# Own keys and gates in float32 from the loaded weights, a new order of the first pieces, a shorter warm-up

### What is the reference?

```python
def mlstm_mixer(xn, state, w_in, b_gate, g_out, w_out):
    p = (xn @ w_in).astype(jnp.float32)          # xn = rmsnorm(x, g_mix)
    q, k, v, o, gi, gf = jnp.split(p, [...], axis=-1)
    gates = soft_cap(jnp.concatenate([gi, gf], axis=-1) + b_gate)
    ig = gates[..., :H_A]
    lf = jax.nn.log_sigmoid(gates[..., H_A:])
    # chunked scan with running-max stabiliser: state C, n, m
    final, h = lax.scan(mlstm_chunk, state, xs)
    ...
```

### Which lines change?

The own keys (32 products) and the gates are now float32 products of the weights as loaded and of the own tokens times the gain (`full`, written by VectorE), in place of fp32r products of split weights and split tokens, whose parts were added afterwards. GpSimd copies the gate columns into a small tile, with gaps of zeros, so that both gates come from one group of products (36 weight columns). For q = 0 to 2 the own keys and gates go before `first_keys`, for q = 3 after it. The transfers of the start begin with the own tokens. ScalarE and VectorE copy the keys of chunk 0 out before other work; the sum of squares of the own tokens is multiplied after the first third of `prior_keys(1)`; ScalarE squares prior chunk 0 later; the warm-up has 8 products instead of 11.

```diff
-WARM_UP = 11
+WARM_UP = 8
...
-            for q in range(N_WK):
+            def first_chunk(q):
                 sync.dma_start(raw[:, 0, 2 * q * P:2 * (q + 1) * P], prior_t[0][:, 2 * q * P:2 * (q + 1) * P])\
                     .then_inc(loaded[0] if q == 0 else t0_loaded[q], 16)
+
+            for q in range(N_WK):
+                sync.dma_start(xT[:, pair(q), :], own[:, pair(q), :]).then_inc(own_loaded[q], 16)
                 if q == 0:
-                    for k, done in enumerate((loaded[1], wk0_second)):
-                        cols_ = slice(k * 2 * HALF, (k + 1) * 2 * HALF)
-                        sync.dma_start(raw[:, 1, cols_], w_keys[0][:, cols_]).then_inc(done, 16)
+                    sync.dma_start(raw[:, 1, 0:2 * HALF], w_keys[0][:, 0:2 * HALF]).then_inc(loaded[1], 16)
+                    first_chunk(0)
+                    sync.dma_start(raw[:, 1, 2 * HALF:4 * HALF], w_keys[0][:, 2 * HALF:4 * HALF]).then_inc(wk0_second, 16)
                 else:
+                    first_chunk(q)
                     sync.dma_start(raw[:, wk_load(q), :], w_keys[q]).then_inc(loaded[wk_load(q)], 16)
-                sync.dma_start(xT[:, pair(q), :], own[:, pair(q), :]).then_inc(own_loaded[q], 16)
...
+            nc.gpsimd.memset(wg[:, :, :, :], 0.0).then_inc(wg_zero, 1)
+            pool.wait_ge(wg_zero, 1)
+            for q in range(N_WK):
+                pool.wait_ge(loaded[wk_load(q)], 16)
+                if q == 0:
+                    pool.wait_ge(wk0_second, 16)
+                nc.gpsimd.tensor_copy(wg[:, pair(q), :, 0:H], raw_wk(q)[:, :, :, 2 * DK:HALF]).then_inc(wg_ok, 1)
...
-                pe.wait_ge(x0_ok, q + 1)
-                for h in range(H):
-                    out = bank[OWN_BANK[h]]
-                    cols_ = slice((h % 2) * DK, (h % 2 + 1) * DK)
-                    for k in range(2 * q, 2 * q + 2):
-                        pe.matmul(out[:, 0:TOK2], wk_hi[:, k, h // 2, cols_], both(hs, k), start=(k == 0), stop=False)
-                        ins = pe.matmul(out[:, TOK:TOK2], wk_lo[:, k, h // 2, cols_], hs[:, k, 0, :], start=False,
-                                        stop=(k == KD - 1))
...
+                pe.wait_ge(loaded[wk_load(q)], 16)
+                for k in range(2 * q, 2 * q + 2):
+                    pe.wait_ge(xg_ok, k + 1)
+                    if k == 1:
+                        pe.wait_ge(wk0_second, 16)
+                    for h in range(H):
+                        cols_ = slice((h % 2) * DK, (h % 2 + 1) * DK)
+                        ins = pe.matmul(bank[OWN_BANK[h]][:, 0:TOK], raw_wk(q)[:, k % 2, h // 2, cols_], full[:, k, :],
+                                        start=(k == 0), stop=(k == KD - 1))
+                        if k == KD - 1:
+                            ins.then_inc(own_mm, 1)
+
+            def gates(q):
+                pe.wait_ge(wg_ok, q + 1)
+                for k in range(2 * q, 2 * q + 2):
+                    ins = pe.matmul(bank[0][0:32 + H, 0:TOK], wg[:, k, :, :].rearrange("p j c -> p (j c)")[:, 0:32 + H],
+                                    full[:, k, :], start=(k == 0), stop=(k == KD - 1))
+                return ins
+
+            for q in range(N_WK - 1):
                 own_keys(q)
-            for j in range(2):
-                ins = from_keys(bank[j][0:H, :], j, slice(2 * DK, HALF))
-            ins.then_inc(gate_mm, 1)
-            pe.wait_ge(own_summed, 1)
-            pe.wait_ge(own_added, 1)
-            pe.matmul(bank[SSQ][:, 0:TOK], ones[:, :], acc[:, :], start=True, stop=True).then_inc(ssq_mm, 1)
-            prior_keys(1)
+                gates(q)
+                first_keys(q)
+            first_keys(N_WK - 1).then_inc(used, 1)
+            own_keys(N_WK - 1)
+            gates(N_WK - 1).then_inc(gate_mm, 1)
+
+            def own_squares():
+                pe.wait_ge(own_summed, 1)
+                pe.matmul(bank[1][:, 0:TOK], ones[:, :], acc[:, :], start=True, stop=True).then_inc(ssq_mm, 1)
+
+            prior_keys(1, own_squares)
...
             key_copy(0)
-            for h in range(H):
-                act.wait_ge(own_mm, h + 1)
-                act.activation(part_b[:, h, :], halves(OWN_BANK[h])[1], ACT.Copy).then_inc(own_b, 1)
-            act.wait_ge(gate_mm, 1)
-            for j in range(2):
-                ins = act.activation(zb[:, j, :], bank[j][0:H, TOK:TOK2], ACT.Copy)
-            ins.then_inc(gate_b, 1)
+            upper(load_of(2))
             act.wait_ge(consts_ok, 1)
             root(0)
-            upper(load_of(2))
+            square_prior(0)
...
+            inverse(0)
             for h in range(H):
-                dve.wait_ge(own_b, h + 1)
-                dve.tensor_tensor(kT[:, h, :], halves(OWN_BANK[h])[0], part_b[:, h, :], ALU.add).then_inc(own_added, 1)
-            dve.wait_ge(gate_b, 1)
+                dve.wait_ge(own_mm, h + 1)
+                dve.tensor_tensor(kT[:, h, :], bank[OWN_BANK[h]][:, 0:TOK], rinv[:, :], ALU.mult).then_inc(own_ok, 1)
+            dve.wait_ge(gate_mm, 1)
             for j in range(2):
-                ins = dve.tensor_tensor(trow[:, j, :], bank[j][0:H, 0:TOK], zb[:, j, :], ALU.add)
-            link(ins)
-            inverse(0)
-            dve.tensor_tensor(trow[:, :, :], trow[:, :, :], over(rinv[0:H, :], 2), ALU.mult).then_inc(gate_z, 1)
+                ins = dve.tensor_tensor(trow[:, j, :], bank[0][32 * j:32 * j + H, 0:TOK], rinv[32 * j:32 * j + H, :], ALU.mult)
+            ins.then_inc(gate_z, 1)
```

More of the change, by code:

```diff
@@ L104 @@
 M_ROW, W_ROW, E_ROW = 0, 1, 2
-HELD = 2 * SPLIT * KD * P + 4 * TOK + 2 * H * VE + 2 + 3 * H * TOK + KD * TOK2
+HELD = 2 * SPLIT * KD * P + KD * 64 + 2 * H * VE + 2 + 3 * H * TOK + KD * TOK2
 SEGS = [(0, OWN), (OWN, TOK)]
@@ L208, in build @@
             lo = pa("lo", [P, SPLIT, KD, P], dt=F32R)
-            part_b = pa("part_b", [P, 4, TOK])
+            wg = pa("wg", [P, KD, 2, 32])
             c_own = pa("c_own", [P, H, VE])
@@ L213, in build @@
             rows = pa("rows", [P, H, 3, TOK])
-            with ExitStack() as sub:
-                hs = pa("hs", [P, KD, 2, TOK], sub, F32R)
             with ExitStack() as sub:
@@ L269, in build @@
             bias15 = pa("bias15", [H, 2])
-            zb = pa("zb", [H, 2, TOK])
             trow = pa("trow", [H, 2, TOK])
@@ L317, in build @@
         added = sem("added")
[L319 to L323, removed]
+        squared_own, own_summed, wg_zero, wg_ok = (
+            sem(x) for x in ("squared_own", "own_summed", "wg_zero", "wg_ok"))
+        xg_ok, x_squared, key_act, key_dve = (
+            sem(x) for x in ("xg_ok", "x_squared", "key_act", "key_dve"))
+        gate_mm, gate_z, gate_act, own_mm, own_ok, qo_ok = (
+            sem(x) for x in ("gate_mm", "gate_z", "gate_act", "own_mm", "own_ok", "qo_ok"))
         prior_rms, prior_z, prior_sp, prior_masked, tails_ok, suffix_mm = (
@@ L383, in pair @@
             return slice(2 * q, 2 * q + 2)
-        def halves(b):
-            return bank[b][:, 0:TOK], bank[b][:, TOK:TOK2]
         @block.sync
@@ L398, in load @@
                         sync.wait_ge(wk_low, 2 * old)
+                        sync.wait_ge(own_mm, H)
+                        sync.wait_ge(wg_ok, old)
                     elif is_split_load(old):
@@ L473, in _ @@
         def _(pe):
-            def both(x, k):
-                return x[:, k, :, :].rearrange("p a t -> p (a t)")
             def dense(out, m, x, ready=None):
@@ L536, in sum_squares, with prior_keys @@
                 pe.matmul(bank[SSQ][:, 0:TOK], ones[:, :], acc[:, :], start=True, stop=True).then_inc(ssq_mm, 1)
-            def prior_keys(c):
+            def prior_keys(c, between=None):
                 free = 1 if c == 1 else c - 1
@@ L548, in prior_keys @@
                 for n, (x, w) in enumerate(((hi, wk_hi), (hi, wk_lo), (lo, wk_hi))):
+                    if n == 1 and between is not None:
+                        between()
                     if x is lo:
@@ L555, in prior_keys @@
                 ins.then_inc(used, 1)
[L557 to L561, removed]
-                                    stop=(k == KD - 1))
-                return ins
             pe.wait_ge(consts_ok, 1)
@@ L586, in own_keys @@
             def own_keys(q):
-                pe.wait_ge(x0_ok, q + 1)
-                for h in range(H):
-                    out = bank[OWN_BANK[h]]
-                    cols_ = slice((h % 2) * DK, (h % 2 + 1) * DK)
-                    for k in range(2 * q, 2 * q + 2):
-                        pe.matmul(out[:, 0:TOK2], wk_hi[:, k, h // 2, cols_], both(hs, k), start=(k == 0), stop=False)
-                        ins = pe.matmul(out[:, TOK:TOK2], wk_lo[:, k, h // 2, cols_], hs[:, k, 0, :], start=False,
-                                        stop=(k == KD - 1))
-                    if q == N_WK - 1:
-                        ins.then_inc(own_mm, 1)
@@ L599, in _ @@
[L599 to L602, removed]
-                own_keys(q)
-            for j in range(2):
```

(70 more changed lines are left out.)

### What did one profiled run look like?

One profiled execution on the slowest core, in us unless ns is written; L12 is line 12 of the kernel. 1 busy time (PEld: TensorE's weight loads), 2 busy tenths in 40 slices (PEclk: granted clock), 3 DMA queues, 4 the chain that ended last, 5 costly groups with the idle time before them and its releaser, 6 DMA issues.

```text
span 562.4 us, 10105 instructions; the slowest of 8 cores (559.9 to 562.4 us)
## 1 busy us (share of the span) xinstructions
PE 552.1 (98%) x4329; PEld 539.4 (96%) x4329; DVE 187.4 (33%) x497; ACT 132.1 (23%) x281; POOL 3.6 (1%) x8
## 2 busy tenths in 40 slices
PE   8999999999999999999999999999999999999994
PEld 7999998889999999999999999999999999999994
DVE  3653138655536421212111232444224212111113
ACT  5665426263521200000000132311002000000001
POOL 0000000000000100000000000000000000000000
PEclk8999999999999999999999999999999999999998
DMA  8979579412332799989888788785688888888821
GB/s 224 302 213 318 183 210 288 145 37 75 115 112 75 261 272 299 314 289 263 295 269 277 263 254 258 222 261 185 195 300 265 285 266 273 263 266 274 272 86 42
DMA packets 37092, 127.48 MB, mean 227 GB/s; under 512 B 4372, under 2 KB 6552, under 8 KB 37016
## 3 DMA queue, kind: packets, MB, share of 16 engines
q1 hardware_dynamic: 36464, 125.62, 70.9%
q10 hardware_dynamic: 584, 1.22, 0.9%
HBM read 125.04 MB, written 1.78 MB: 226 GB/s over the span
## 4 chain that ended last, share of the span: by engine, by line
PE 96%; DVE 1%; DMA 1%; ACT 1%; SPq 0%; issue 0%; DVEq 0%; ACTq 0%
PE bank L483 47%; PE bank L516 24%; PE bank L693 7%; PE bank L553 6%; PE bank L493 2%; PE bank L720 2%; PE bank L593 1%; DMA raw<-w_keys 1%; PE bank L582 1%; PE bank L878 1%; PE bank L770 1%; PE bank L594 0%; PE bank L760 0%; PE bank L748 0%; PE bank L560 0%; PE bank L879 0%
## 5 line engine op out<-in xcount | busy, mean ns | idle before, releaser
L483 PE MATMUL bank<-full,raw 128*128 128x144 f32 x2144 | 268.3, 287 | 0.8 <-DVE cols_s L1324 0.8
L483 PEld LDWEIGHTS bank<-full,raw 128*128 128x128 f32 x2144 | 264.3, 190 | 1.4 <-DVE cols_s L1324 1.1
L516 PE MATMUL bank<-hid,raw 128*128 128x144 f32 x704 | 86.6, 286 | 0.0
L516 PEld LDWEIGHTS bank<-hid,raw 128*128 128x128 f32 x704 | 86.4, 190 | 0.0
L1478 DVE TENSOR_TENSOR summed<-bank,rinv 128x144 f32<-128x144 f32 x44 | 13.5, 307 | 131.2 <-PE bank L483 131.1
L1109 ACT ACTIVATE sg<-summed 128x144 f32<-128x144 f32 x44 | 14.2, 323 | 148.8 <-DVE summed L1479 148.8
L1455 DVE TENSOR_TENSOR xT<-xT,bank 128x144 f32<-128x144 f32 x32 | 9.7, 304 | 104.7 <-PE bank L516 104.7
L1097 ACT ACTIVATE sq<-xT 128x144 f32<-128x144 f32 x32 | 10.3, 323 | 125.4 <-DVE xT L1455 125.4
L1164 DVE TENSOR_TENSOR lo<-raw,hi 128x1024 fp32r<-128x1024 f32 x21 | 25.3, 1219 | 26.1 <-ACT hi L918 26.1
L516 PE MATMUL bank<-gated,raw 128*128 128x144 f32 x256 | 31.6, 286 | 0.0
L516 PEld LDWEIGHTS bank<-gated,raw 128*128 128x128 f32 x256 | 31.4, 190 | 0.0
(11 more groups left out here) (248 smaller groups left out, 512.1 us busy)
## 6 DMA issues: line engine op xcount, KB each, us to landing
raw<-units SPq DMA_DIRECT2D x208, 512.0 KB, 4.8
xp<-prior_x SPq DMA_DIRECT2D x7, 512.0 KB, 6.7
raw<-prior_x SPq DMA_DIRECT2D x7, 512.0 KB, 4.8
raw<-prior_t SPq DMA_DIRECT2D x6, 512.0 KB, 8.8
raw<-w_keys SPq DMA_DIRECT2D x3, 520.0 KB, 8.5
rows<-rows_d ACTq DMA_DIRECT2D x1, 864.0 KB, 9.7
xT<-own SPq DMA_DIRECT2D x4, 144.0 KB, 7.6
raw<-w_keys SPq DMA_DIRECT2D x2, 260.0 KB, 5.5
```

Source lines behind the costliest of these rows:

```text
L483: ins = pe.matmul(out, raw_piece(m)[:, k, :], x[:, k, :], start=(k == 0), stop=(k == KD - 1))
L516: ins = pe.matmul(bank[b][:, 0:TOK], raw_piece(m)[:, t % KD, :], x[:, k, :], start=(k == 0), stop=(k == nk - 1))
```

### What were the times without the change?

| what | before |
|---|---|
| median of 3 runs | 563.62 us |
| the profiled execution's own time | 564.23 us |
| its span on the slowest core (core 6) | 562.4 us |
| TensorE matmul busy | 552.1 us (98%) |
| VectorE, ScalarE, GpSimd busy | 187.4, 132.1, 3.6 us |
| granted TensorE clock, 8 to 12, 12 to 16, 16 to 20 us | 0.70, 0.87, 1.00 |
| share of the DMA engines, 16 to 20, 24 to 28, 28 to 32 us | 1.01, 1.02, 0.20 |
| chain of work that ended last | PE 96%, DVE 1%, DMA 1%, ACT 1% |

### What was expected?

TensorE was taken to bound the start as the rest: 0.85 us from products plus 0.8 us from starting sooner, 1.65 us, less 0.2 us for the gate wait, about 1.45 us gained: 562.2 us, range 560.9 to 563.7.

### Did it help?

Change in run time: +1.3%.

| | before | after |
|---|---|---|
| median, 5 runs each | 563.55 us | 570.9 us |
| ratio to before (95% interval) | | 1.0127 (1.011 to 1.0144) |
| the profiled execution's own time | 564.23 us | 569.45 us |
| span of the slowest core (core 6 in both) | 562.4 us | 567.7 us |
| TensorE matmul busy | 552.1 us | 551.3 us |

What follows compares the result with a forecast made beforehand.

Steps and rivals of the forecast that it cites:

- some 7 us to spare: Transfers of later chunks: they start later because their squares on ScalarE do, but each has some 7 us of slack.
- The saving in products: TensorE's start: own keys lose 0.3 us as float32 products, gates give 1.15 us; 0.85 us net gain.
- The earlier start: TensorE begins about 0.6 us sooner and about 1 us of small gaps fill; 1.6 us at half clock, worth 0.8 us.
- The clock at the start: Start of the kernel: earlier work runs at half clock, and the clock rises where it did before, near 13 us.
- The wait of the gates: Before chunk 2: gates ready after 5.5 us, or 6.8 if the table load shows; wait up to 0.8 us, charged 0.2.
- The rival named for the other side: Start: half clock about 3.4 us longer (1.7 us) plus 0.8 us gate wait, about 564.5 us; slower by over 0.2%: 0.11.

### Why was the prediction wrong?

**The main cause was seen and dismissed.** The forecast was 562.2 us; measured were 570.9 us against 563.55 us. It had noticed that transfers of later chunks would start later because ScalarE's squares do, and said that each has some 7 us to spare. That step failed. The postponed square of prior chunk 0 frees the buffer that the transfer queue waits for, so the issue of the next prior rows moved from 21.5 us to 31.5 us, and the load of the state and the tokens of chunk 4 behind it in the queue moved with it; the DMA engines lay idle from 24 to 31.5 us. The tokens did have slack: no wait for them shows. The prior rows had none: ScalarE squares them in its own list ahead of key copies, stood 4.36, 1.51 and 1.44 us waiting for them, and copied the keys out so late that TensorE waited 2.19 and 1.91 us for free banks before chunks 4 and 5. With that one line put back in the changed kernel the time was 565.21 us beside 563.86 us; with that one line moved in the old kernel and nothing else it was 568.59 us. The one line is thus worth 4.7 us alone and 5.7 to 6.0 us within the change (570.9 - 565.21, or 7.35 - 1.35 with each beside its own before), out of the 7.35 us that the change cost.

**A change that takes work off a critical engine can still lose.** The prediction asked of each transfer whether its data came in time for TensorE. It did not ask whether the data came in time for the instruction of ScalarE that stands in front of what TensorE waits for.

**The saving in products was too large.** It was put at 0.85 us: own keys 7.7 to 8.0 us, gates 3.15 to 2.0 us. In the trace eight own products take 25.66 - 23.61 = 2.05 us, so 32 take 8.2 us, and two gate products 26.27 - 25.66 = 0.61 us, so eight take 2.4 us. The net is 7.7 + 3.15 - 8.2 - 2.4 = 0.25 us. The gates were sized by the pace of the long groups of the later stages, 0.25 us a product; in groups of two they cost 0.3 us each. Why was not looked into.

**The earlier start was right, its worth was not.** TensorE began 2.3 us sooner on the slowest core (4.74 against 7.04 us; 0.6 us had been expected), but ran out of weights: the second half of the first piece, which now came after the own tokens and the piece of chunk 0, ended a wait of 2.44 us. In the median of the cores chunk 1 began at 25.0 us before and after, although 0.25 us of the sum of squares had moved behind it. Sending that half ahead of chunk 0's piece, on top of the square put back, moved the start of chunk 1 from 24.9 to 23.0 us, so the wait, with the fall of the clock that followed it on some cores, is what ate the gain.

**The clock at the start was taken too simply.** The sum priced all work before 13 us at half clock. On the slowest core the durations say half, full, half, full. The earliest work did run at half: the first eight matmul instructions of the own keys took 1.74 us, 0.22 us each, where later sixteen take 2.12 us, 0.13 each, and the warm-up of the kernel before took 0.23 us an instruction. The windows give a granted clock of 1.00 for these first 6 us, which the durations contradict. Then the clock was up (0.41 us at 7.38 us as at 13.50 us for the same two instructions of chunk 0's keys), fell to 0.50 from 10 to 12 us and came back near 13 us, the time that the prediction had assumed:

```profile
1.16 5.06 PE L568 MATMUL bank<-ones 128*128 128x128 f32 x22 [1.16 <-DVE ones L1194]
...
7.38 0.41 PE L582 MATMUL bank<-wk_hi,lo 128*128 128x260 f32 x2
...
13.50 0.41 PE L582 MATMUL bank<-wk_hi,lo 128*128 128x260 f32 x2
```

On this core TensorE had stood still before the fall, for 0.82 us in the kernel before and 2.44 us in the changed one. From 8 to 12 us two cores of eight are below 1.00 before, at 0.59 and 0.70, and four after, at 0.57 to 0.67. On the Trainium skill's page "TensorE: Matmul & The Clock Gate", section "What's actually happening", this reads: "the default state is throttled, and activity releases the throttle." The trace agrees in this much: the warm-up and the first products ran at half pace and what followed them at full pace, and with the wait for weights cut from 2.2 to 0.6 us the slowest core kept a granted clock of 1.00 from 8 to 12 us, where it had been 0.50.

**The wait of the gates was seen rightly, as up to 0.8 us.** The prediction charged 0.2 us for it and had 6.8 us from the start of chunk 1 to the gates if the table load was not hidden. It was not (28.78 us, behind the product of the sum of squares at 28.30 us), and the gates were ready 33.12 - 26.27 = 6.85 us after that start. So the term should have been 0.8 us: each core of the kernel with the square put back shows the 0.8 us. With it and with the sum of squares now inside the stretch, the way from chunk 1 to the queries is 35.8 us where it was 34.55 us. That 1.3 us is close to the 1.35 us by which this kernel is slower than before; the rest of its differences about cancel, which is a reading and was not separated further.

**The rival named for the other side was not the one that came.** It had the clock at half for about 3.4 us longer and the gate wait on top, 564.5 us. Its gate wait was real. The clock did not stay low longer on the slowest core (0.90 from 12 to 16 us where it had been 0.87), though it fell on more cores. Neither is the main part of the loss.

### What carries over to other kernels?

Before a small piece of work on an engine off the critical path is moved later, look up what it frees: a buffer that a transfer queue waits for holds back all that stands behind it in that queue, critical or not. Then follow the late data to every consumer, and ask what stands behind each consumer in its engine's list; here a square done at 45.76 us, whose sum is first read at 62.91 us, delayed the copy that TensorE needed next. A section called "Optimization Strategy" in the Trainium skill's "Perfetto Trace Analysis" advises to find the gaps of the engine in question and what will update the semaphore it waits on; in this trace the gap of 2.19 us names ScalarE's key copy first, and only its predecessor's wait of 1.51 us names the transfer.

### What did the runs show of the hardware?

- A wait can cost more than its length. In the old kernel with the square late, core 4 waited 2.95 us, and the sixteen products after it took 3.5 us in place of 1.9 us; the granted clock from 44 to 50 us was

```profile
44.00:50.00 6.00, 3.20 (x15) 3.20 (x16) 2.63 (x4) 4.55 (x7) 0.00 (x0) 0.73 0.87 278
```

  It does not always come: in the changed kernel core 6 waited 2.19 us with the clock at 1.00 behind it, while core 5, after a wait of 1.91 us, ran at 0.50 from 52 to 54 us. Since the slowest of eight cores sets the time, such a fall on any core can lengthen the kernel.
- The start of chunk 1 differs by 2.4 us between the cores of one execution of the old kernel (24.3 to 26.7 us), while the stage behind it takes 34.55 us on each. The spread comes in the first 16 us: the third pair of feature tiles starts at 14.1 to 16.6 us, and from there each core takes 10.1 to 10.2 us to chunk 1. The two cores with a granted clock below 1.00 from 8 to 12 us (0.59 and 0.70) are the two latest, at 26.1 and 26.7 us.
- On one chip the granted clock was 0.88 to 0.94 from 200 to 300 us and 0.92 to 0.94 from 400 to 500 us on every core of the four kernels traced there, with 0.94 to 1.00 between, and the kernel before took 590.95 us there; what set it was not looked into.
